# u and v rows gathered together from one table, weights made per four rows, and v sums kept in PSUM over all heads of a tile

### What does this kernel compute?

```python
def peer_ffn(x, w_q, sub_keys, u, v):
    B, S, D = x.shape
    xt = x.reshape(B * S // PEER_CHUNK, PEER_CHUNK, D)
    f32 = jnp.float32

    def chunk(xc):
        q = (xc @ w_q).reshape(PEER_CHUNK, PEER_HEADS, 2, PEER_DKEY // 2)
        s = jnp.einsum('chpk,hpnk->chpn', q, sub_keys).astype(f32)
        sv, si = lax.top_k(s, PEER_TOPK)
        cand = sv[:, :, 0, :, None] + sv[:, :, 1, None, :]
        cand_idx = si[:, :, 0, :, None] * PEER_NKEYS + si[:, :, 1, None, :]
        cv, ci = lax.top_k(cand.reshape(PEER_CHUNK, PEER_HEADS, PEER_TOPK * PEER_TOPK), PEER_TOPK)
        e = jnp.take_along_axis(cand_idx.reshape(PEER_CHUNK, PEER_HEADS, -1), ci, axis=-1)
        gate = jax.nn.softmax(cv, axis=-1)
        h = jax.nn.gelu(jnp.einsum('cd,chkd->chk', xc, u[e]).astype(f32))
        return jnp.einsum('chk,chkd->cd', (gate * h).astype(xc.dtype), v[e])

    return lax.map(chunk, xt).reshape(B, S, D)

def setup_inputs(seed: int = 0) -> dict:
...
def reference(...):
    ...
        x = x + jnp.concatenate([o_diff, o_nsa], axis=-1) @ w_out[l]
        x = x + peer_ffn(rms_norm(x, norm_ffn_g[l]), peer_w_q[l], peer_sub_keys[l],
                         peer_u[l], peer_v[l])
    return rms_norm(x, final_norm_g)
```

### Which lines change?

The host lays u and v side by side in one table with rows of 8 KB. One gather brings both rows of 128 experts (1 MB) into one ring of 8 slots of 8 KB for each partition, the SBUF that the two rings had. A slot is free when its v half has been used. Weights are made per batch of four rows within the unit: three small VectorE operations, a tanh and four one-column products on ScalarE, and then three diagonals, double-buffered. TensorE uses a v row four rows after its dot's place in the order instead of sixteen, and keeps the sum in PSUM over all 8 heads of a tile (banks 0 and 1 for the first three tiles, 4 and 5 for the last), so that VectorE adds it once for each tile.

```diff
@@ -59,6 +59,7 @@
 RING = 8
 VD = TOPK // 4
 VP = TOPK - VD
+BATCH = 4
 GELU_C, GELU_S = 0.044715, 0.7978845608028654
@@ -199,12 +204,11 @@
         wo = {0: at(132, KD, D), 2: at(36, KD, D)}
         wo_chunk = [at(36, D), at(84, D), at(88, D)]
-        u_ring = at(100, RING, D)
-        v_ring = at(132, RING, D)
+        ring = at(100, RING, 2 * D)
         hx = [at(164, 1, D), at(168, 1, D), at(68, GT, D)]
         hxT = [at(172, KD, P), at(172, KD, P), at(172, KD, GT * P)]
         qT = at(180, 2, GT * P)
-        diag = at(182, VP, P)
+        diag = at(182, 2 * (BATCH - 1), P)
         s_sb = at(190, 2, P)
         s_cut = at(191, P)
         cand = at(191.5, 256)
@@ -244,9 +248,11 @@
         grec = sb("grec", [P, 1])
         gate = sb("gate", [P, TOPK])
         hdot = sb("hdot", [P, 2, TOPK])
-        gel = sb("gel", [P, 4, TOPK])
-        th = sb("th", [P, TOPK])
-        wgt = sb("wgt", [P, 2, TOPK])
+        cube = sb("cube", [P, BATCH])
+        arg = sb("arg", [P, 2, BATCH])
+        gated = sb("gated", [P, 2, BATCH])
+        th = sb("th", [P, 2, BATCH])
+        wgt = sb("wgt", [P, 2, BATCH])
         ps = [ctx.enter_context(nc.psum_tensor(f"bank{i}", [P, 512], F32)) for i in range(8)]
@@ -301,7 +307,7 @@
         wo_d = A["w_out"][0].rearrange("(k p) n -> p k n", p=P)
         wq_d = A["peer_w_q"][0].rearrange("(k p) n -> p k n", p=P)
         sk_d = A["peer_sub_keys"][0].rearrange("h s n k -> h n s k")
-        u_d, v_d = A["peer_u"][0], A["peer_v"][0]
+        uv_d = A["peer_uv"]
         scr = nc.dram_tensor("bias_rows", (N_BIAS, BIAS_L), F32).ap()
         scr2 = nc.dram_tensor("bias_copies", (P, N_BIAS * BIAS_L), F32).ap()
@@ -449,6 +455,9 @@
         def dense_steps(g):
             return attention_steps(g) + POST[g]
+
+        def sum_banks(t):
+            return ps[4:6] if t == NT - 1 else ps[0:2]
         def unit_at(g, s, stage):
@@ -602,58 +611,40 @@
             g.affine_select(out=row_ok[:, :], in_=row_ok[:, :], compare_op=ALU.is_ge, fill=0.0,
                             base=-(CMP_LEN - 1), pattern=[[0, 1]], channel_multiplier=1).then_inc(s_pool, 1)
-            def gather(ring, table, sems, slot, j):
-
-                g.indirect_dma_start(ring[:, j % RING, :], None, table,
-                                     bass.IndirectOffsetOnAxis(eidx[:, slot, j:j + 1], 0)).then_inc(sems[j % RING], 16)
-
             def turn():
                 g.sem_inc(s_turn, 1)
-            def u_gather(n, slot, j, full):
+            def gather(n, slot, j, full):
+
                 if full:
-                    g.wait_ge(s_dot, TOPK * n + (j - RING + 1))
-                    turn()
-                gather(u_ring, u_d, s_u, slot, j)
-
-            def v_gather(n, slot, j, full):
-                if full:
-
-                    before = j - RING
+                    freed = j - RING
                     if on_dve(j):
-                        g.wait_ge(s_vdv, VD * n + (before // 4 + 1))
-                    elif before >= 0:
-                        g.wait_ge(s_vmm, VP * n + (pe_rows(before) + 1))
+                        g.wait_ge(s_vdv, VD * n + (freed // BATCH + 1))
+                    elif freed >= 0:
+                        g.wait_ge(s_vmm, VP * n + (pe_rows(freed) + 1))
                     else:
                         g.wait_ge(s_vmm, VP * n + (pe_rows(j + RING) + 1 - VP))
                     turn()
-                gather(v_ring, v_d, s_v, slot, j)
+                g.indirect_dma_start(ring[:, j % RING, :], None, uv_d,
+                                     bass.IndirectOffsetOnAxis(eidx[:, slot, j:j + 1], 0)).then_inc(s_row[j % RING], 16)
             def unit(n, slot):
+                first = isinstance(n, int) and n == 0
+                if first:
+                    g.wait_ge(s_wo_ps, 2)
+                    turn()
                 g.wait_ge(s_prep, n + 1)
                 turn()
-                first = isinstance(n, int) and n == 0
-                second = isinstance(n, int) and n == 1
                 for j in range(TOPK):
-                    if first and j == 4:
-                        g.wait_ge(s_wo_ps, 2)
-                        turn()
-                    if first and j == RING:
-                        for ahead in range(RING):
-                            v_gather(0, 0, ahead, False)
-                    u_gather(n, slot, j, not first or j >= RING)
-                    if not first and not (second and j < RING):
-                        v_gather(n - 1, (slot - 1) % 4, j, not second or j >= RING)
+                    gather(n, slot, j, not first or j >= RING)
             for n in range(GU):
                 unit(n, n % 4)
             with g.Fori(GU // 4, NU // 4) as quad:
                 for s in range(4):
                     unit(quad * 4 + s, s)
-            for j in range(TOPK):
-                v_gather(NU - 1, (NU - 1) % 4, j, True)
         @block.scalar
         def _(act):
@@ -813,17 +804,22 @@
                 step(0, s)
 
-            def weights(n, slot):
-
-                act.wait_ge(s_th_in, n + 1)
-                act.activation(th[:, :], gel[:, 2, :], ACT.Tanh, scale=GELU_S).then_inc(s_th, 1)
-                if not (isinstance(n, int) and n == 0):
-                    act.wait_ge(s_vmm, n * VP)
-                act.wait_ge(s_w, n + 1)
-                for j in range(TOPK):
-                    if not on_dve(j):
-                        act.activation(diag[:, pe_rows(j), :], ident, ACT.Copy,
-                                       scale=wgt[:, slot % 2, j:j + 1]).then_inc(s_dg, 1)
+            def weights(n, b):
+
+                act.wait_ge(s_th_in, n * 8 + (2 * b + 2))
+                act.activation(th[:, b % 2, :], arg[:, b % 2, :], ACT.Tanh, scale=GELU_S).then_inc(s_th, 1)
+                act.wait_ge(s_th, n * 4 + (b + 1))
+                for r in range(BATCH):
+                    one = gated[:, b % 2, r:r + 1]
+                    ins = act.activation(wgt[:, b % 2, r:r + 1], th[:, b % 2, r:r + 1], ACT.Identity, scale=one,
+                                         bias=one)
+                ins.then_inc(s_w, 1)
+                act.wait_ge(s_w, n * 4 + (b + 1))
+                if not (isinstance(n, int) and n == 0 and b < 2):
+                    act.wait_ge(s_vmm, n * VP + (BATCH - 1) * (b - 1))
+                for r in range(BATCH - 1):
+                    act.activation(diag[:, (b % 2) * (BATCH - 1) + r, :], ident, ACT.Copy,
+                                   scale=wgt[:, b % 2, r:r + 1]).then_inc(s_dg, 1)
             def unit(n, slot, k, w, dense, prep):
@@ -832,20 +828,22 @@
                         if w == P or slot % 2 == 0:
                             head(k, w)
                         scores(n + 2)
+                    if on_dve(j):
+                        weights(n, j // BATCH)
                     if dense and (n, j) in places:
                         step(*places[(n, j)])
+                    if isinstance(n, int) and n == 0 and j == 5:
+                        gate_exps(1, 1)
                     if dense and (n, j) == PREPARE_2:
                         gate_exps(2, 2)
                     if j == J_GATE and not (isinstance(n, int) and n in (0, 1, NU - 1)):
                         gate_exps(n + 1, (slot + 1) % 4)
-                weights(n, slot)
             head(0, P)
             scores(0)
             gate_exps(0, 0)
             head(1, P)
             scores(1)
-            gate_exps(1, 1)
             for n in range(GU):
@@ -855,7 +853,7 @@
                 unit(n, n % 4, head_of(n + 2) if n < NU - 2 else None, GT * P, False, n < NU - 2)
             for t in range(NT):
-                act.wait_ge(s_acc, max(n for n in range(NU) if tile_of(n) == t) + 1)
+                act.wait_ge(s_acc, t + 1)
                 square_sum(x[:, t, :], D, 28 + t)
                 if t >= NT - 2:
@@ -1136,13 +1134,18 @@
             def v_sum(n, slot, j):
-                if j == 0 and not (isinstance(n, int) and n == 0):
-                    pe.wait_ge(s_acc, n)
+                t = tile_of(n) if isinstance(n, int) else GROUPS[NG - 1][slot % 2]
+                opens = isinstance(n, int) and n == FIRST_OF_TILE[t] and j == 0
+                closes = isinstance(n, int) and n == LAST_OF_TILE[t] and j == TOPK - 2
+                if opens and t < NT - 1:
+                    if t:
+                        pe.wait_ge(s_acc, t)
+                elif opens:
+                    pe.wait_ge(s_hxT, 2 * NT)
                 pe.wait_ge(s_dg, n * VP + (pe_rows(j) + 1))
-                pe.wait_ge(s_v[j % RING], n * 32 + 16 * (j // RING + 1))
                 for c in range(2):
-                    ins = mm(ps[c][:, :], diag[:, pe_rows(j), :], v_ring[:, j % RING, c * 512:(c + 1) * 512],
-                             start=j == 0, stop=j == TOPK - 2)
+                    ins = mm(sum_banks(t)[c][:, :], diag[:, (j // BATCH % 2) * (BATCH - 1) + j % BATCH, :],
```

(146 more changed lines are left out.)

### What did one profiled run look like?

The page is one execution under the profiler, slowest core; times in us unless marked ns, Lnnn a source line. Parts: engine busy times, 40 slices in busy tenths (PEclk is TensorE's granted clock), DMA queues, the critical chain, the costliest instruction groups (busy, mean ns, idle before and its releaser), DMA issues.

```text
span 1813.3 us, 17504 instructions
## 1 busy us (share of the span) xinstructions
PE 1396.6 (77%) x4249; PEld 730.4 (40%) x4249; DVE 1262.5 (70%) x3059; ACT 326.4 (18%) x980; POOL 1140.8 (63%) x1036
## 2 busy tenths in 40 slices
PE   6999964888778899999788676767676667776666
PEld 3466743544333455555444232323232323232222
DVE  1102329898678899998839778787877777877763
ACT  3002312131122223323202111111111111111002
POOL 0000016687767567777737777777777777777773
PEclk9999885998999889999989888888898889888788
DMA  8724029899999999999998999999999999999996
GB/s 255 183 72 148 1 88 385 295 375 380 405 404 405 365 346 384 399 396 379 394 344 323 384 372 390 377 388 373 407 388 371 388 377 387 407 374 371 356 371 260
DMA packets 215707, 610.42 MB, mean 337 GB/s; under 512 B 29024, under 2 KB 78345, under 8 KB 215478
## 3 DMA queue, kind: packets, MB, share of 16 engines
q0 software_dynamic: 147456, 536.94, 77.3%
q1 hardware_dynamic: 68150, 72.40, 12.2%
HBM read 606.61 MB, written 6.06 MB: 338 GB/s over the span
## 4 chain that ended last, share of the span: by engine, by line
PE 28%; DVE 25%; DMA 22%; issue 18%; POOL 6%; ACT 1%; DVEq 0%; POOLq 0%; SPq 0%; ACTq 0%
DMA arena<-in_peer_v,eidx 15%; PE bank L1144 10%; DVE arena L1489 7%; PE bank L894 6%; POOL arena L607 6%; DVE arena L1495 3%; DMA arena<-in_peer_u,eidx 3%; PE bank L997 3%; PE bank L892 2%; DMA arena<-in_w_out 2%; PE bank L1042 1%; DMA arena<-in_peer_sub_keys 1%; PE bank L946 1%; DVE arena L1276 1%; DVE arena L1333 1%
## 5 line engine op out<-in xcount | busy, mean ns | idle before, releaser
L1144 PE MATMUL bank<-arena 128*128 128x512 f32 x1536 | 840.0, 688 | 298.7 <-DMA arena<-in_peer_v,eidx 201.3
L607 POOL DMA_INDIRECT arena<-in_peer_u,eidx x512 | 561.4, 1097 | 445.1 <-DVE eidx L1391 262.7
L1489 DVE CUSTOM_DVE_ANT_0 arena<-arena 128x1024 f32<-128x1024 f32 x512 | 620.0, 1227 | 179.3 <-DMA arena<-in_peer_u,eidx 159.6
L607 POOL DMA_INDIRECT arena<-in_peer_v,eidx x512 | 577.9, 1129 | 209.4 <-issue 135.4
L1144 PEld LDWEIGHTS bank<-arena 128*128 128x128 f32 x1536 | 312.1, 218 | 722.7 <-issue 626.2
L661 ACT ACTIVATE arena<-bank 128x256 f32<-128x256 f32 (+6 forms) x198 | 83.6, 431 | 757.3 <-PE bank L1055 214.8
L1495 DVE SCALAR_TENSOR_TENSOR arena<-arena,wgt 128x1024 f32<-128x1024 f32 x128 | 164.4, 1284 | 18.9 <-DMA arena<-in_peer_v,eidx 17.5
L1042 PEld LDWEIGHTS bank<-arena 128*128 128x128 f32 x768 | 131.5, 221 | 51.4 <-issue 46.6
L1042 PE MATMUL bank<-arena 128*128 128x128 f32 (+1 forms) x768 | 150.0, 343 | 0.0
L825 ACT ACTIVATE arena<-arena,wgt 128x128 f32<-128x128 f32 x384 | 115.7, 387 | 21.9 <-DVE wgt L1515 21.9
L894 PE MATMUL bank<-arena 128*128 128x512 f32 x256 | 110.4, 593 | 1.1 <-ACT arena L683 1.1
(11 more groups left out here) (143 smaller groups left out, 947.1 us busy)
## 6 DMA issues: line engine op xcount, KB each, us to landing
arena<-in_peer_w_q SPq DMA_DIRECT2D x24, 1024.0 KB
arena<-in_w_out SPq DMA_DIRECT2D x2, 4096.0 KB, 25.9
arena<-in_peer_u,eidx POOLq DMA_INDIRECT x512, 7.2
arena<-in_peer_v,eidx POOLq DMA_INDIRECT x512, 7.1
arena<-in_w_in SPq DMA_DIRECT2D x7, 1024.0 KB, 5.4
arena<-in_w_out SPq DMA_DIRECT2D x8, 512.0 KB, 10.1
bias_copies<-bias_rows SPq DMA_DIRECT2D x1, 3840.0 KB
arena<-in_peer_sub_keys SPq DMA_DIRECT2D x24, 128.0 KB
```

Of the source, the lines that this page charges most:

```text
L607: g.indirect_dma_start(ring[:, j % RING, :], None, table, bass.IndirectOffsetOnAxis(eidx[:, slot, j:j + 1], 0)).then_inc(sems[j % RING], 16)
L1144: ins = mm(ps[c][:, :], diag[:, pe_rows(j), :], v_ring[:, j % RING, c * 512:(c + 1) * 512], start=j == 0, stop=j == TOPK - 2)
L1489: v.tensor_tensor_reduce(r, r, hx_of(t), 1.0, 0.0, ALU.mult, ALU.add, hdot[:, slot % 2, j:j + 1]).then_inc(s_dot, 1)
```

### How long did it take before?

| | |
|---|---|
| median of 3 runs | 1824.85 us (1823.04 to 1833.87) |
| the profiled execution | 1815.08 us, span 1813.3 us |
| busy: TensorE matmul, VectorE, ScalarE, GpSimd | 77%, 70%, 18%, 63% |
| mean granted TensorE clock | 0.886 of full speed |
| gathers | 1024 of 512 KB, 536.94 MB in all |
| HBM read | 606.61 MB, mean 338 GB/s over the span |

### What did the forecast say?

The prediction took gathers on GpSimd to pace the expert stage, and afterwards a loop of eight shared slots. From 1825 us it took 36 us for late pairs and 15 us for the drain: about 1775 us, between 1695 and 1870.

### What happened to the run time?

The kernel now needs 9.5% more time.

The changed kernel takes 1997.63 us (median; 1995.17 to 2002.06) against 1823.94 us: 1.0946 times as long, with a 95% interval of 1.0908 to 1.0983. The forecast was 1775 us.

The account below looks back on a forecast made before the run.

Parts of the forecast that it names:

- the early units taken as unchanged: Dense part with attention steps: they delay slot release on three in-order engines, so time per row pair was taken as unchanged.
- dense steps in the loop: Rival: dense steps and top-k pieces give 3.3 us over 210 dense pairs, 2.9 late, about 1880 us; any slowdown over 1%: 0.27.
- the loop of the late units: Eight slots, batches of four: 13.7 us + 3T = 8T, T about 2.7 us a pair late, 36 us less over 300 pairs.
- The weights: In the slot loop, making a batch's weights takes about 2.5 us, with a diagonal at 0.39.
- GpSimd did fall off the path: Expert stage: half as many gathers, about 1.4 us each for twice the bytes, so GpSimd no longer sets the pace.
- room in the DMA engines: Late expert stage: 420 GB/s possible against 383, so 2.50 us a pair instead of 2.82; at most about 160 us late.
- The shorter drain: End of the kernel: the long last drain of v rows goes, giving some 15 us.
- The fewer additions of PSUM sums: VectorE: the change takes away 28 of 32 additions of the PSUM sums; no separate time given.

### Why was the prediction wrong?

The prediction said that the time falls from 1825 to 1775 us. It rose to 1998 us.

**The main cause.** In the changed kernel one slot holds the u row and the v row of an expert, and the next u row can't be fetched before TensorE has summed an old v row. With eight slots this closes a loop: gather, dot on VectorE, whatever follows the dot in VectorE's order, whatever precedes the v matmul in TensorE's order, the v matmul, and the gather again. GpSimd stood idle for 1028 us before gathers until a v matmul ended; in the kernel before it was 53 us, as u rows had slots of their own that a dot alone gave back. When u and v got two rings and two gathers again, with the weights per four rows and the sums in PSUM left as they are, the kernel took 1899 us, and with the v gathers four rows behind the u gathers 1840 us. These two edits of the gathers alone returned 158 of the 174 us. What share of the first 99 us is due to the separate slots, and what to a u row that lands by itself after 6.3 us rather than with its v row after 8.4 us, was not told apart.

**The step that failed most: the early units taken as unchanged.** The prediction took the time for a row pair as unchanged in the units that carry attention steps (0 to 13). It rose there from 677/224 = 3.0 to 846/224 = 3.8 us, 169 us over units 0 to 13, of 184 us between the spans. One turn of the loop in the trace shows how: TensorE idles 2.49 us for an attention operation of VectorE (L1325), which stands behind a dot that waited 4.18 us for a gather, and only after the attention matmuls (L982, L944) do the v matmuls free the slots for which GpSimd has waited 8.74 us. Over these units TensorE waited 65 us for that operation, where it had waited 10.5 us before, and GpSimd 563 us for v matmuls, where it had waited 27 us: u rows had slots that a dot alone gave back, and the dots and the attention steps went on. That order of work and not the weights holds these units, as without waiting for weights they took 840 us; how many of the 169 us belong to the attention steps, no run shows. The Trainium skill, "TensorE: Matmul & The Clock Gate" (Part 2: What happens when you issue a matmul), states that "The MATMULs themselves stay in program order"; the trace agrees, with L982 at 781.18, L944 at 782.62 and L1147 at 784.20 us. The prediction had written a loop for the dots and weights, and counted none of the work of other kinds that stands between them in the engines' orders. It did name dense steps in the loop as the strongest way to the other side, with 3.3 us a pair and 1880 us; but it put the loss at 55 us, where it was 174.

**The step that was mis-sized: the loop of the late units (14 to 30, without attention steps).** It was put at 3T + 13.7 us for the first row of a batch, with a landing of 7.2 us that would fall towards 5.5, and the sum of one v row as two matmuls of 1.4 us, which gave 2.74 us a row pair, taken as 2.7, and 36 us less over the late units. Measured were 819/272 = 3.0 us, where the kernel before had 781/272 = 2.9: 38 us more. The chain of waits of the changed kernel around 1465 to 1489 us has the binding loop (start us, us, what; L1487 is the dot, L810 the tanh, L814 the weights, L821 a diagonal, L1147 the v matmul, L629 the gather):

```profile
1465.08 9.51 DMA arena<-in_peer_uv,eidx
...
1474.67 1.09 issue
1475.76 0.09 DVE hdot L1487
...
1476.27 0.21 ACT th L810
...
1476.81 0.94 ACT wgt L814 x3
...
1477.77 0.41 ACT arena L821
...
1478.22 6.60 PE bank L1147 x8
...
1485.62 0.93 POOL arena L629
...
1488.57 9.26 DMA arena<-in_peer_uv,eidx
```

It runs from one fourth gather of a burst to the one eight rows later, 23.5 us, or 2.9 us a row. The landing is 9.5 us. Slots come free in bursts, and the gathers of a burst land one after another: of the next four, issued from 1470.49 to 1475.71 us, the dot of the first began at 1477.38 us and that of the last at 1485.72 us, each as soon as its rows were in. The sums in the loop are eight matmuls, 6.6 us. A v row takes four of those, not two: the trace has 1536 for the 384 rows of TensorE, in the kernel before as well, where a row cost 840/384 = 2.2 us and not 1.4. The release waits for two rows here. These eight also ran at a low granted clock. TensorE had waited 4.24 us for their diagonal, and they took 0.83 us each at a clock of 0.56 of full speed, that is mostly at 1.2 GHz; the six from 1489.4 us on took 0.43 us each at 1.00, that is at 2.4 GHz:

```profile
1478.20:1484.80 6.60, 6.58 (x9) 2.85 (x10) 4.09 (x7) 0.82 (x3) 1.26 (x1) 0.56 0.85 346
1489.40:1492.00 2.60, 2.59 (x6) 1.25 (x7) 1.46 (x4) 0.54 (x2) 0.11 (x1) 1.00 1.02 372
```

At 0.43 us each the eight would take 3.5 us, so the clock cost about 3 us of this turn of 23.5, an estimate from these rows. The weights were sized well: 2.4 us from the end of the dot to the first v matmul, forecast 2.5. That this loop does bind the late units is shown from both sides: with v rows used unweighted and nothing waiting for the weights, these units took 733 us instead of 819, and with 1.2 us more in the weights 849 us. In the early units the same two runs changed 846 us to 840 and 851: there the weights are off the path.

**What was right.** GpSimd did fall off the path: its busy time went from 1141 to 589 us, since a gather of twice the bytes took 1.15 us as well. There was room in the DMA engines above the 378 GB/s of the late units before, though less than the 420 GB/s that the prediction took from four microseconds: with nothing waiting for the weights these units had 401 GB/s with the engines 98% busy, or 2.7 us a row pair and not 2.5. The changed kernel could use neither. The shorter drain was forecast as some 15 us; unit 31 with the end took 21 us less. The fewer additions of PSUM sums and the batches of four together cost little: with the gathers apart and the v gathers behind, all of them still in, the kernel took 1.009 times the time of before, with 37 us more in the early units and 16 us less at the end.

**A loss that followed from the loss.** The v matmuls took 742 ns on average instead of 688, 66 us more of TensorE's time. In units 0 to 13 the granted clock was 0.84 of full speed against 0.90; with the gathers apart and the v gathers behind it was 0.89, and the matmuls took 692 ns. The slower matmuls stand in the loop themselves, as the eight above show, but no run shows their share of the 174 us.

### What carries over to other kernels?

Before two buffers with different lifetimes are merged, write down for each what gives it back: a shared slot lives as long as the later user, and the earlier load then waits for it. Draw the whole loop from one load to the load that reuses its slot, with everything that the in-order engines have between its steps, foreign work included; add up the last item of a batch as well as the first. Fewer and larger transfers help only where the issuing engine or the transfer sets the pace and enough slots are free to keep it busy.

### What did the runs show of the hardware?

An indirect gather of 128 rows of 8 KB took GpSimd 1148 ns on average, and one of 128 rows of 4 KB 1069 to 1129 ns: twice the bytes cost it hardly more. The number of rows was 128 in every run. The landing was longer for more bytes and where the DMA engines moved more. For 512 KB its median was 6.3 us where the late units had 367 GB/s (two rings, same order), 7.0 us at 374 GB/s (v gathers four rows later) and 7.1 to 7.2 us at 378 GB/s (the kernel before). For 1 MB it was 8.0 us at 346 GB/s (longer weights), 8.4 us at 360 GB/s (the changed kernel) and 11.0 us at 401 GB/s (no wait for the weights). The Trainium skill, "DMA: Bandwidth & Descriptors" (Anatomy of one DMA — SWDGE (gpsimd) path), fits a duration of 2.0 us plus the bytes at 436 GB/s, an estimate of 4.4 us for 1 MB from that page. The trace has none that short: in the changed kernel the shortest landing of such a gather between 950 and 1950 us was 5.4 us, and the median 8.5 us.

```profile
DMA to landing us min/median/max: 5.4/8.5/18.0
```
